# Key products between the rounds of the block inversion in a DeltaNet kernel

## The diff under test

A new function issues a head's 48 key and value products with the 24 key products (bank 0) first and the 24 value products (bank 1) after them. Two key products follow each direction of rounds 3 to 8 of the inversion, 24 in all. The chain keeps the 24 value products: four ahead, then one after each step. For the last head the 42 products of the first output block go into the inversion, four after each direction of a round, and the 42 of the second block go beside the chain, two after each step; none are left after it.

```diff
--- before.py
+++ after.py
@@ -1514,7 +1514,7 @@
         ORDER = [(0, 1, 2, 3), (1, 0, 3, 2)]
         ACT_ROUNDS = [0, 1, 2, 4, 6, 8]
         CONV_AFTER = [(0, 0), (0, 1), (1, 0), (1, 1), (2, 0), (3, 1), (4, 0), (5, 1), (6, 0), (7, 1)]
-        BESIDE = 2
+        LAST_HEAD = 6 * (KT - 1)
 
         def gates_pe(pe):
             pe.wait_ge(gba_ready, 2)
@@ -1654,6 +1654,17 @@
                                  (hh, hl, hh)[part_][:, k, c0:T], start=n < 2, stop=n >= 6 * KT - 2)
                 if n == 6 * KT - 1:
                     last.then_inc(blk_done[s], 1)
+
+        def project_keys_first(pe, h, n0, n1):
+
+            for n in range(n0, n1):
+                i, k, part_ = n // (3 * KT), n % (3 * KT) // 3, n % 3
+                if n in (0, 3 * KT // 2):
+                    weights_in(pe, int(n > 0), 0, BASE["gdn"] // 2 + h)
+                last = pe.matmul(PS[:, i, :], (whi, whi, wlo)[part_][:, 0, (2 * k + i) * P:(2 * k + i + 1) * P],
+                                 (hh, hl, hh)[part_][:, k, :], start=n % (3 * KT) == 0, stop=n % (3 * KT) == 3 * KT - 1)
+                if n == 6 * KT - 1:
+                    last.then_inc(blk_done[0], 1)
 
         def gdn_pe(pe):
             project_pe(pe, 0, 0, 0, 6 * KT, meets_norm=True)
@@ -1745,6 +1756,15 @@
                 if h:
                     turn_output(h - 1)
 
+            def fill_round(h, n):
+
+                if n == 0:
+                    need(pe, "at", h, 3)
+                if h + 2 < H:
+                    project_keys_first(pe, h + 2, 2 * n, 2 * n + 2)
+                elif h == H - 1:
+                    mix_first(0, min(4 * n, LAST_HEAD), min(4 * n + 4, LAST_HEAD))
+
             def invert(h):
                 for rnd in range(10):
                     for d in range(2):
@@ -1792,6 +1812,8 @@
                             for c in range(NCH):
                                 last = small(pe, PS[sub(d), banks[2], c * SUB:(c + 1) * SUB], BT[sub(d), d, c, :], BB[sub(d), d, c, :], d, d)
                         told(last, "prod")
+                        if 3 <= rnd < 9:
+                            fill_round(h, 2 * (rnd - 3) + d)
 
             def mix(s, ab, k):
 
@@ -1817,24 +1839,25 @@
 
             def chain(h):
                 kf, qf = (t[:, :, :].rearrange("p a t -> p (a t)") for t in (ck[h % 2], cq[h % 2]))
-                at_ = [0]
+                first, end_, each = (3 * KT, 6 * KT, 1) if h + 2 < H else (0, LAST_HEAD, 2)
+                at_ = [first]
 
                 def beside(n):
-                    end = min(at_[0] + n, 6 * KT)
+                    end = min(at_[0] + n, end_)
                     if h + 2 < H:
-                        project_pe(pe, h + 2, 0, at_[0], end)
+                        project_keys_first(pe, h + 2, at_[0], end)
                     elif h == H - 1:
-                        mix_first(0, at_[0], min(end, 6 * (KT - 1)))
+                        mix_first(1, at_[0], end)
                     at_[0] = end
 
                 need(pe, "at", h, 3)
-                beside(2 * BESIDE)
+                beside(4)
                 for j in range(NCH):
                     if j:
                         for d in range(2):
                             need(pe, "S", h, 2 * (j - 1) + d + 1)
                             told(pe.matmul(PS[:, 4 + d, chunk(0)], kf[:, chunk(ORDER[d][j])], S[:, d, :], start=True, stop=True), "RS")
-                            beside(BESIDE)
+                            beside(each)
                     if j >= 2:
                         for d in range(2):
                             if j == 3:
@@ -1873,7 +1896,6 @@
                 if h + 1 < H:
                     prepare(h + 1)
 
-            mix_first(1, 0, 6 * (KT - 1))
             need(pe, "on", H - 1, 1)
             for c in range(2):
                 last = pe.transpose(PS[:, 4, chunk(c)], on[:, c, :], const("eye"))
```

## What the kernel has to compute

```python
def step(state, inp):                       # per head, chunk of 64, both directions
    qd, kd, uv, wk, at, gl = inp
    v_new = uv - wk @ state
    o = qd @ state + at @ v_new
    state = state * gl + kd.T @ v_new
    return state, o

p = h @ w_in                                # keys, values, queries, z of all heads
q, k, v = silu(short_conv(p[..., :3 * D_MODEL], conv_w))     # q, k also l2-normalised
lhs = eye + strict_lower((k * beta) @ k.T * decay)
u_val = solve(lhs, v * beta);  w_key = solve(lhs, k * beta * exp(gcum))
o = scan(step, 0, ...)                      # forward and backward direction, summed
y = (rms_norm(o, norm_g) * silu(z)) @ w_out
x = x + gate * y
```

## Where the time went without the edit

| | |
|---|---|
| time, median of 3 (lowest to highest) | 2126.27 us (2125.89 to 2126.41) |
| the profiled execution: its time, its span | 2121.65 us, 2119.8 us |
| PE busy, share of the span | 1976.4 us, 93% |
| DVE busy | 1499.8 us, 71% |
| ACT busy | 706.6 us, 33% |
| mean granted TensorE clock | 0.968 |
| share of PE in the chain that ended last | 78% |

### Its profile

The page is one execution under the profiler, slowest core; times in us unless marked ns, Lnnn a source line. Parts: engine busy times, 40 slices in busy tenths (PEclk is TensorE's granted clock), DMA queues, the critical chain, the costliest instruction groups (busy, mean ns, idle before and its releaser), DMA issues.

```text
span 2119.8 us, 37552 instructions
## 1 busy us (share of the span) xinstructions
PE 1976.4 (93%) x14838; PEld 1672.1 (79%) x14838; DVE 1499.8 (71%) x2273; ACT 706.6 (33%) x1126; POOL 603.1 (28%) x465
## 2 busy tenths in 40 slices
PE   3999999997999899999989999998999999879997
PEld 0778778775977688888768888886888898779996
DVE  8969768757944894867989486347577777755555
ACT  2322222223243421221243122225455555426332
POOL 2244674654933120211422021131000000022113
PEclk6999999998899999999999999999999999989999
DMA  8365665656633354543435353232111111114553
GB/s 326 135 249 183 216 221 189 211 176 251 243 104 119 138 189 147 178 161 139 179 119 198 119 195 130 92 92 72 42 42 51 52 42 47 37 61 159 179 179 98
DMA packets 85633, 305.04 MB, mean 144 GB/s; under 512 B 9856, under 2 KB 21632, under 8 KB 76032
## 3 DMA queue, kind: packets, MB, share of 16 engines
q1 hardware_dynamic: 80896, 285.41, 39.4%
q0 software_dynamic: 2304, 9.44, 1.1%
q10 hardware_dynamic: 2304, 8.39, 1.0%
HBM read 275.94 MB, written 27.26 MB: 143 GB/s over the span
## 4 chain that ended last, share of the span: by engine, by line
PE 78%; DVE 11%; POOL 3%; ACT 3%; issue 3%; DVEq 1%; DMA 1%; SPq 0%; ACTq 0%; POOLq 0%
PE PS L228 39%; PE PS L219 6%; PE PS L221 6%; PE PS L220 6%; PE PS L1653 6%; PE PS L1640 6%; DVE wlo L264 2%; DVE rstd L386 1%; PE PS L1071 1%; PE PS L620 1%; POOL hidl L603 1%; PE PS L1236 1%; PE PS L1045 1%; ACT whi L258 1%; DVE raw L1332 1%
## 5 line engine op out<-in xcount | busy, mean ns | idle before, releaser
L264 DVE TENSOR_TENSOR wlo<-raw,whi 128x1024 fp32r<-128x1024 f32 x314 | 477.4, 1560 | 82.1 <-ACT whi L258 80.2
L228 PE MATMUL PS<-hh,whi 128*128 128x512 f32 (+1 forms) x1536 | 442.6, 370 | 36.3 <-DVE hl L407 29.3
L228 PE MATMUL PS<-hl,whi 128*128 128x512 f32 (+1 forms) x1536 | 438.2, 367 | 0.0
L228 PE MATMUL PS<-hh,wlo 128*128 128x512 f32 (+1 forms) x1536 | 437.8, 366 | 0.0
L258 ACT ACTIVATE whi<-raw 128x1024 fp32r<-128x1024 f32 x300 | 301.3, 1052 | 278.0 <-PE PS L221 246.1
L228 PEld LDWEIGHTS PS<-hh,whi 128*128 128x128 f32 x1536 | 277.1, 191 | 91.2 <-issue 34.8
L228 PEld LDWEIGHTS PS<-hl,whi 128*128 128x128 f32 x1536 | 279.3, 190 | 47.1
L228 PEld LDWEIGHTS PS<-hh,wlo 128*128 128x128 f32 x1536 | 279.0, 190 | 47.0
L601 POOL CAST hidh<-gt 128x512 f32 (+2 forms) x88 | 61.9, 704 | 858.3 <-DVE gt L549 858.3
L219 PE MATMUL PS<-hidh,whi 128*128 128x512 f32 (+1 forms) x704 | 257.9, 366 | 12.0 <-POOL hidl L603 9.4
L221 PE MATMUL PS<-hidh,wlo 128*128 128x512 f32 (+1 forms) x704 | 255.4, 363 | 0.0
(11 more groups left out here) (336 smaller groups left out, 2818.3 us busy)
## 6 DMA issues: line engine op xcount, KB each, us to landing
modw<-in_mod_w SPq DMA_DIRECT2D x72, 1024.0 KB, 5.0
raw<-in_w_gdn SPq DMA_DIRECT2D x32, 512.0 KB, 4.1
cxd<-cx POOLq DMA_DIRECT2D x16, 576.0 KB, 4.0
cxS<-cxd SPq DMA_DIRECT2D x8, 1152.0 KB, 5.7
raw<-in_w_f0p0a SPq DMA_DIRECT2D x16, 512.0 KB, 7.0
vwd<-vws ACTq DMA_DIRECT2D x16, 512.0 KB, 6.4
raw<-in_w_f0p1a SPq DMA_DIRECT2D x16, 512.0 KB, 5.9
raw<-in_w_glu SPq DMA_DIRECT2D x16, 512.0 KB, 4.5
```

What stands on the lines that cost most here:

```text
L228: ended = pe.matmul(dst, of[:, slot, c:c + P], moving, start=first and part_ == 0, stop=last and part_ == 2)
L264: dve.tensor_tensor(wlo[:, s, c], raw[:, s, c], whi[:, s, c].bitcast(F32), ALU.subtract)\
```

## Measured

Change in run time: +1.3%.

| | before | after |
|---|---|---|
| time, median (lowest to highest) | 2126.34 us (2125.89 to 2127.04) | 2151.82 us (2148.88 to 2153.54) |
| ratio, 95% interval | | 1.0127 (1.0114 to 1.0139) |
| profiled execution: span | 2119.8 us | 2151.7 us |
| PE busy | 1976.4 us, 93% | 2005.9 us, 93% |
| DVE busy | 1499.8 us | 1498.1 us |

The changed kernel is 25.5 us slower by the medians. The two profiled executions lie 31.9 us apart: that of before took 2121.65 us, 4.7 us less than the median, and that of after 2153.54 us, 1.7 us more than it.

A forecast was written before the change was run, and what follows sets the result against it. TensorE was taken to bound the kernel around the change. Six heads at +0.8 us (+5 us together) and the last head at +2 us summed to +7 us, 2133 us; predicted 2132 us, range 2119 to 2143 us.

The forecast's parts named there:

- TensorE bounds the kernel there, so moved products are paid again: Inversion and recurrence: 24 key products moved are paid again in the inversion, 5.5 us a head, except where TensorE idles.
- The inversion grows by 4.3 us a head: Inversion: 24 products of about 0.23 us add 5.5 us, less 1.2 us filled idle time: +4.3 us a head.
- The term for the waits: Inversion: of 2.1 us in which TensorE idles, the moved products fill 1.2 us a head.
- The recurrence gives back 3.0 us, not 5.5: Recurrence: falls from 19.3 to 16.3 us a head, -3.0 us, with VectorE the limit and TensorE newly idle behind it.
- the best case: Heads 0 to 5: net near 0 a head, without 0.8 us mutual waits and with the 0.5 us pause after the chain gone.
- The last head costs 2 us net: Last head: 4.9 us more in its inversion, 1 us in idle time; some 2 us won before the transposes: +2 us.
- the expected 2 us: Last head, before the last transposes: only some 2 us can be won, since normalisation takes time of its own.
- Half of the products' time disappears between the small products, 2117 us: Inversion: issue limits small products, half of 5.5 us disappears, each head gains 1.5 us; faster by over 0.2% had chance 0.22.
- the prediction's sum, +7 us: Whole kernel: +0.8 us a head, +5 us together for six heads, and +2 us for the last head: 2133 us.

## Review

### Why the prediction was right in direction and wrong in size

The main cause of the loss: each visit of whole-array products to an inversion (12 in each of heads 0 to 5, 11 in the last) makes TensorE change between 64 by 64 tiles and the whole array and back, which costs about 0.32 us beyond the products. Added to the kernel before in the same 12 places of all eight inversions, a whole-array float32 product made the mean inversion 3.83 us longer than small-tile products of the same length did, and the kernel 29 us slower (2162.08 against 2133.12 us). With all moved products in a single block, so with one visit, the changed kernel fell from 2151.82 to 2136.79 us; 2 us of this are the chip's, on which the kernel before was that much faster. The page "TensorEngine Tiling (Array Packing)" of the Trainium skill says under "Key Properties" that a change of tiling mode drains TensorE; it gives no figure. With a price for the change of shape the trace agrees, though it doesn't show that a drain is what it consists of: one direction of a round took 0.94 us and takes 1.71 us with two products of 0.23 us each behind it, 0.31 us more than it and they need.

- **TensorE bounds the kernel there, so moved products are paid again**: right. The prediction expected the 24 products to cost in the inversion what they had cost in the recurrence, but for TensorE's idle time. Before, PE was busy for 14.71 of 16.90 us in head 1's inversion and for all of the recurrence's 18.90 us. Even in the single block the inversions of heads 0 to 5 grew by 5.8 us, while recurrence and preparation together gave back 4.1 us.
- **The inversion grows by 4.3 us a head**: this is the step that failed. It grew by 7.9 us in heads 0 to 5. The prediction added 24 products at 0.23 us, 5.5 us, and took off 1.2 us for idle time that they fill. The 0.23 us was taken from the recurrence, where the neighbours use the whole array too; for the changes of shape the sum had nothing. Between small tiles, 12 changes of 0.32 us, 3.8 us, come on top. The term for the waits was a little low: of 2.8 us of small-tile products added in the same places, 1.6 us cost nothing. 5.5 + 3.8 - 1.6 gives 7.7 us. That term was also read from one head: the 2.1 us that TensorE was idle in head 1 are the most of any, the mean over the heads is 1.15 us. The trace of before had the missing price, in the preparation, where small products already meet projections of 256 columns. Its timeline of TensorE:

```profile
1599.27 0.68 PE L1640 MATMUL PS<-consts,NT 64*64 64x64 f32 x16
1599.88 0.50 PE L1653 MATMUL PS<-hh,whi 128*128 128x256 f32 x2
1600.22 0.39 PE L1653 MATMUL PS<-hl,whi 128*128 128x256 f32 x2
1600.45 0.40 PE L1653 MATMUL PS<-hh,wlo 128*128 128x256 f32 x2
...
1601.64 0.40 PE L1653 MATMUL PS<-hl,whi 128*128 128x256 f32 x2
1601.97 0.68 PE L1640 MATMUL PS<-consts,NT 64*64 64x64 f32 x16
```

  The small group takes 0.61 us to the next start and not 0.47, the first pair 0.34 us, the next 0.23, the last 0.33. These are 0.14 + 0.10 + 0.10 us. Multiplied by the number of visits, they would have added about 4 us a head, 28 us in all, and so taken the forecast from 2133 to about 2161 us, above the range given and above the 2151.82 us measured.
- **The recurrence gives back 3.0 us, not 5.5**: right in kind, a little low. Twenty-four products fewer are 5.5 us less work for TensorE, and the prediction let VectorE take over as the limit after 3.0 us. It gave back 3.8 us. Head 6's recurrence, with no product beside it, had taken 14.2 us between the same marks, and the thinned ones now take 15.1 us, with VectorE busy for 12.09 of 15.11 us. The idle time that came in for TensorE is behind ScalarE, though, and not behind VectorE as the prediction had it: before the last recurrence products (L1883) it now waits 0.85 us a head for the scaled copy o. The waits of PE after, from 1450 to 1900 us (total, times, longest):

```profile
PE PS L1883 <- ACT o L2038: 7.3, 7, 2.1
```

  Before, that wait was there once, 2.1 us, in head 6, and is there still. ScalarE's timeline after, in head 1, shows why the copy is late: it stands in program order behind a table load and eight other operations, with no pause between them, while the product that it copies had started at 1601.47 us (L1865). VectorE is a close second, without a pause from 1592.37 to 1603.75 us.

```profile
1599.97 1.28 ACT L1968 ACT_TABLE_LOAD   x1
1601.27 2.17 ACT L1968 ACTIVATE DTm<-PS,vec 128x128 f32<-128x128 f32 x8
1603.28 0.68 ACT L2038 ACTIVATE o<-PS,vec 128x128 f32<-128x128 f32 x2
```

  No run took this work off ScalarE, so what it is worth isn't shown. VectorE's pause behind the recurrence went too, as the best case had it: 0.45 us a head less in the preparation.
- **The last head costs 2 us net**: the same step failed; it cost 8.2 us. Its inversion was to grow by 3.9 us (4.9 us of products, 1 us of them in idle time) and grew by 8.0 us: 11 changes at 0.32 us are 3.5 us of the difference. The mean granted clock in this inversion was 0.96 before and 0.95 after, which by an estimate (5% of 23.36 us against 4% of 15.38 us) is another 0.6 us. Before the last transposes the expected 2 us were won: from the last sum of the recurrence to the first product behind the transposed output it took 6.6 us (1871.13 to 1877.73) and takes 4.7 us (1903.44 to 1908.15). Of this only 0.4 us is left at the end of the profiled kernel. In the 50 us behind that last sum the mean granted clock was 0.80 before and 0.76 after, which may be where some of it went; no run isolated it, and the stretch to the end differed by up to 1.2 us between the kernel before and three variants of it that leave it alone.
- **Half of the products' time disappears between the small products, 2117 us** (the prediction's strongest other way): false for these products. With small-tile products added, 1.6 of 2.8 us a head did disappear between the rounds. With whole-array products the changes, 3.8 us a head, took more than that back.

Six heads at +3.6 us and the last at +8.2 us are 30 us of the 31.9 us between the profiles. The 83 changes (12 in each of six heads, 11 in the last) at 0.32 us are 27 us, about the whole loss: the rest of the prediction's sum, +7 us, was roughly cancelled by what the recurrence, the preparation and the waits gave beyond it. How the 6.4 us between the profiles' difference and the medians' 25.5 us divide is not known, since executions of one kernel lay up to 7.6 us apart in these runs.

### What to carry to other kernels

Count the changes between small tiles and the whole array on TensorE, not only the products, and price a product by rows where its neighbours are those that it will have. Whole-array work that has to go among small-tile products goes in one block: here this alone was worth 13 us (25.5 us slower than the kernel before became 12.5 us slower, each measured beside it on one chip), though even so the move lost. And work moved off a stretch that TensorE bounds pays only if it goes where TensorE waits; here the stretch that gave up 5.5 us of work became 3.8 us shorter, since waits for the other engines came in, and the stretch that received it could take up only 1.6 us for nothing.

### What the runs showed of the hardware that was not expected

- The price of leaving and re-entering the 64 by 64 tiles is 0.32 us, nearly the same for a float32 and a float32r visitor (0.34 us), and doesn't visibly depend on how long the visit is (one product, two, or 24). It lies on both sides: 0.10 to 0.14 us into the whole array, 0.11 us behind the first product and about 0.1 us on the way back.
- It does not show as idle time of PE, whose busy time rose from 14.71 of 16.90 us to 23.25 of 24.38 us; the distances between starts show it. The timeline of the weight loads (PEld) after has idle time in front of each return and puts it down to a VectorE copy:

```profile
1574.05 0.19 PEld L1664 LDWEIGHTS PS<-hh,wlo 128*128 128x128 f32 x1
1574.15 0.19 PEld L1664 LDWEIGHTS PS<-hh,whi 128*128 128x128 f32 x1
1574.71 0.54 PEld L1640 LDWEIGHTS PS<-consts,X 64*64 64x64 f32 x16 [0.36 <-DVE X L2176]
```

  It is 0.36 us in front of every return in head 1, whatever copy is named, so it isn't a wait for the copy. Most of it is the time of the visit's last product, from 1574.38 to 1574.71 us.
- What the trace shows beside the price is that no weight load runs ahead across a change. In the single block a load starts 0.23 us ahead of its product (1572.30 and 1572.53 us for the third one), and among small tiles 0.03 to 0.06 us ahead. The first load behind each change starts together with its product, as at 1574.05 and 1574.71 us here, where the rows of both engines have the same start. Whether the 0.32 us is the price of these uncovered loads or of something else in the change isn't shown.
